# Twelve adaptive rows in a sparse attention stage: at which marks VectorE adds them

### What does this kernel compute?

```python
def second_block(x, c, positions, ada_w, ada_b, ...):
    cond = jax.nn.silu(c.astype(F32))
    ...
        mod = jnp.einsum('bd,sde->sbe', cond, ada_w[i].astype(F32)) + ada_b[i][:, None, :].astype(F32)
        shift, scale, gate = jnp.split(mod.astype(x.dtype), 3, axis=-1)
...
def nsa_mixer(u_q, u_kv, u_g, qk_gain, cmp_pe, cmp_w1, cmp_w2):
    q = rms_norm(u_q.reshape(b, s, g, hpg, d), qk_gain[0])
    k_c = rms_norm(nsa_compress(kv[:, :, 0], cmp_pe[0], cmp_w1[0], cmp_w2[0]), qk_gain[1])
    v_c = nsa_compress(kv[:, :, 1], cmp_pe[1], cmp_w1[1], cmp_w2[1])
    ...
        p_c = jax.nn.softmax(s_c, axis=-1) * jnp.any(ok_c, axis=-1)[:, None].astype(f32)
        o_c = jnp.einsum('bghqc,bcgd->bqghd', p_c.astype(v_c.dtype), v_c)
        ...
        p_s = jax.nn.softmax(s_s, axis=-1)
        o_s = jnp.einsum('bghqk,bgqkd->bqghd', p_s.astype(v_sel.dtype), v_sel)
        ...
        p_w = jax.nn.softmax(s_w, axis=-1)
        o_w = jnp.einsum('bghqk,bkgd->bqghd', p_w.astype(v_wb.dtype), v_wb)
        o = gb[:, :, 0, :, :, None] * o_c + gb[:, :, 1, :, :, None] * o_s + gb[:, :, 2, :, :, None] * o_w
```

### What was edited?

The marks at which the twelve rows are added are other numbers. Two of twelve stood ahead of the units and ten between them; now all twelve stand ahead of the units. The fetches follow, since each is placed 0.1 behind the add that frees its buffer.

```diff
         at_unit = lambda i: 51 + 3.4 * i
-        add_at = [44, 48.6] + [at_unit(i) + 3.95 for i in (0, 1, 3, 4, 6, 7, 9, 10, 11, 12)]
+        add_at = [1.5, 4, 7, 10, 14, 19, 23, 30, 36.5, 40, 44, 48.6]
```

### What did one profiled run look like?

The page is one execution under the profiler, slowest core; times in us unless marked ns, Lnnn a source line. Parts: engine busy times, 40 slices in busy tenths (PEclk is TensorE's granted clock), DMA queues, the critical chain, the costliest instruction groups (busy, mean ns, idle before and its releaser), DMA issues. The chain is left out here.

```text
span 2221.9 us, 31078 instructions
## 1 busy us (share of the span) xinstructions
PE 2083.8 (94%) x12561; PEld 1578.9 (71%) x12561; DVE 1382.3 (62%) x1953; ACT 825.5 (37%) x1077; POOL 140.2 (6%) x239
## 2 busy tenths in 40 slices
PE   7999988899998888999999899999979999999997
PEld 7887767644433333787888878888867887887886
DVE  6897677511111111567887778877978887768445
ACT  4353244311111110444333554444643443554442
POOL 2000100000000000000111001110000111000000
PEclk9999988999999999999999999999999999999999
DMA  8845543799999999546997449985445995535651
GB/s 296 287 135 181 185 159 108 303 396 420 420 421 420 421 420 420 192 152 198 380 355 241 134 134 347 352 304 162 136 139 173 370 349 198 160 116 193 199 183 64
DMA packets 288529, 567.87 MB, mean 256 GB/s; under 512 B 68352, under 2 KB 181504, under 8 KB 263808
## 3 DMA queue, kind: packets, MB, share of 16 engines
q1 hardware_dynamic: 267392, 490.31, 61.9%
q0 software_dynamic: 20992, 75.54, 9.2%
HBM read 564.71 MB, written 1.05 MB: 255 GB/s over the span
## 5 line engine op out<-in xcount | busy, mean ns | idle before, releaser
L324 PE MATMUL ps<-st_hi,sb_h_hi 128*128 128x512 f32 (+1 forms) x728 | 272.9, 375 | 10.2 <-DVE sb_h_lo L1202 4.6
L326 PE MATMUL ps<-st_hi,sb_h_lo 128*128 128x512 f32 (+1 forms) x728 | 265.0, 364 | 0.0
L325 PE MATMUL ps<-st_lo,sb_h_hi 128*128 128x512 f32 (+1 forms) x728 | 264.6, 363 | 0.0
L1882 PE MATMUL ps<-es_raw,moe_hg 128*64 128x512 f32 x904 | 225.1, 604 | 12.4 <-DMA es_raw<-in_w_expert_gate_dram 9.2
L324 PE MATMUL ps<-ring_hi,sb_h_hi 128*128 128x512 f32 (+1 forms) x504 | 191.2, 379 | 3.6 <-DVE sb_h_lo L847 2.1
L326 PE MATMUL ps<-ring_hi,sb_h_lo 128*128 128x512 f32 (+1 forms) x504 | 188.0, 373 | 0.0
L325 PE MATMUL ps<-ring_lo,sb_h_hi 128*128 128x512 f32 (+1 forms) x504 | 187.8, 373 | 0.0
L296 DVE TENSOR_TENSOR st_lo<-ring_raw,st_hi 128x2048 fp32r<-128x2048 f32 (+1 forms) x66 | 148.9, 2256 | 41.8 <-ACT st_hi L286 41.7
L296 DVE TENSOR_TENSOR st_lo<-st_raw,st_hi 128x2048 fp32r<-128x2048 f32 x64 | 146.4, 2288 | 30.3 <-ACT st_hi L286 30.3
L324 PEld LDWEIGHTS ps<-st_hi,sb_h_hi 128*128 128x128 f32 x728 | 139.2, 191 | 35.4 <-issue 10.0
L1882 PEld LDWEIGHTS ps<-es_raw,moe_hg 128*64 128x64 f32 x904 | 70.4, 138 | 125.3 <-issue 123.6
(11 more groups left out here) (764 smaller groups left out, 4167.0 us busy)
## 6 DMA issues: line engine op xcount, KB each, us to landing
t_aw<-in_ada_w_dram POOLq DMA_DIRECT2D x144, 512.0 KB, 6.5
es_raw<-in_w_expert_up_dram SPq DMA_DIRECT2D x58, 1024.0 KB, 26.5
es_raw<-in_w_expert_gate_dram SPq DMA_DIRECT2D x55, 1024.0 KB, 26.1
es_raw<-in_w_expert_down_dram SPq DMA_DIRECT2D x55, 1024.0 KB, 26.7
st_raw<-in_ffn_w_in_dram SPq DMA_DIRECT2D x90, 512.0 KB, 5.9
ring_raw<-in_ffn_w_in_dram SPq DMA_DIRECT2D x86, 512.0 KB, 6.1
ring_raw<-in_ffn_w_out_dram SPq DMA_DIRECT2D x23, 1024.0 KB, 7.3
st_raw<-in_ffn_w_out_dram SPq DMA_DIRECT2D x21, 1024.0 KB, 7.8
```

What stands on the lines that cost most here:

```text
L324: pe.matmul(out, a_hi, b_hi, start=start, stop=False, skip_group_check=True)
L325: pe.matmul(out, a_hi, b_lo, start=False, stop=False, skip_group_check=True)
L326: return pe.matmul(out, a_lo, b_hi, start=False, stop=stop, skip_group_check=True)
L1882: last = pe.matmul(ps[h * SL:(h + 1) * SL, bank, :], M.hg[p // 2 % 2][:, kt, at:at + SL], w[h][:, kt - a, :], start=kt == 0, stop=kt == 7, ...
```

### What were the times without the change?

| | before |
|---|---|
| median of three runs | 2220.12 us (2219.04 to 2222.15) |
| span of the profiled execution | 2221.9 us |
| TensorE busy | 2083.8 us (94%) |
| VectorE busy | 1382.3 us (62%) |
| ScalarE busy | 825.5 us (37%) |
| DMA, mean | 256 GB/s |

### What was predicted before the run?

VectorE's order was taken to set the pace in the stage's first third, TensorE among the units. Early delay 9, adds 2 and clock 2, less 6 from the units, made 7 us slower: 2227 us, range 2218 to 2234.

### Faster or slower?

The edit hardly moved the run time (+0.43%).

| | before | after |
|---|---|---|
| median | 2219.7 us (2214.38 to 2223.2, 10 runs) | 2230.22 us (2223.25 to 2234.95, 10 runs) |
| ratio, 95% interval | | 1.0043 (1.0031 to 1.0055) |
| span of the profiled execution | 2221.9 us | 2222.2 us |

The two profiled spans differ by only 0.3 us. They are single executions, so the stage is read here by distances inside it. They count from its first issue on SyncE's queue (at 235.83 us before, 233.71 us after, so 2.1 us apart although nothing has been changed up to there).

What follows compares the result with a forecast made beforehand.

Steps and rivals of the forecast that it cites:

- the first branch product comes 8 to 10 us late: First third of the stage: VectorE's order sets the pace, so the branch product starts 8 to 10 us late, summed as 9.
- the wait for the first row and its add: Start of the stage: the first row lands late, its add ends near 248 to 250 us, a delay of 3 to 5 us.
- four more adds: Ahead of the low parts at 261.93 us, for which TensorE already waited 0.32 us: 4.8 us more delay.
- SyncE's queue, waiting for those adds: Ahead of the first branch product: the queue waits for the early adds and holds weight fetches back; no separate size given.
- Adds among GELU and the compressed keys: Between the first branch product and the units: adds placed there cost about 2 us.
- a lower clock after new gaps: TensorE's clock falls after the new gaps, costing about 2 us.
- The units give 6 us back: Units freed of ten adds: about 4 us of TensorE's idle time, up to 5 us of clock; counted as 6 us.
- the idle term: Among the units: only about 4 us of TensorE's idle time can go when the ten adds leave.
- The other side: Early delay only 5 us, absorbed by TensorE's work; units give 9 us; about 2215 us. Faster by over 0.2%: chance 0.09.

### Why was the prediction right, and where one term was off?

The kernel became slower by 9.5 us (ratio 1.0043, interval 1.0031 to 1.0055; the medians are 2219.7 and 2230.22 us). The forecast was 2227 us, within a range of 2218 to 2234. **The main cause is that the first five adaptive rows are added on VectorE ahead of the work that TensorE's compression and first branch products wait for.** With only these five moved the kernel took 2227.59 us against 2218.96, by the ratio 8.2 us more (1.0037, 1.0021 to 1.0052). With only the other five moved it took 2221.07, 2.0 us more, which is not clear of zero (1.0009, 0.9997 to 1.0020). With all adds at their new places but cut to one of 1024 columns, so that the adaptive sums are left nearly empty and VectorE's time for them is gone, it took 2222.1 us, by the ratio 2.2 us more and not clear of zero either (1.0010, 0.9995 to 1.0024).

- *In the first third of the stage VectorE's order sets the pace, and the first branch product comes 8 to 10 us late.* Right: in the first of two traces of each kernel it came 36.24 us after the stage's start, and 27.47 before; 8.8 us (36.44 and 27.47 in the second).
- *Of it 3 to 5 us are the wait for the first row and its add, 4.8 us four more adds.* Right in size: the piece that had to follow the first add began 4.0 us later (9.18 to 13.17 us), the three next adds bring it to 7.6 (squares, 13.92 to 21.50), the fifth to 8.8. With the twelve adds cut to one column, at the same places and with the same fetches, 4.5 us of the 8.8 stayed. About 3.6 us are the landing of the first row (the piece behind the first add began after 12.30 us of the stage, and after 8.74 with cut adds at the old places), and about 1 us is weights held back. So about half of the early loss is waiting, most of it for a row issued too shortly before its use, and half is VectorE's time. The Trainium skill (VectorE: DVE Perf Modes, the section on the TRN2 errata) gives an fp32 add of two tensors as (N+151)/0.96 ns, 1224 ns for 1024 columns by an estimate from it. The low parts of the weights, which are operations of this kind, take 1.22 to 1.23 us in these traces, as that rule has it; an adaptive add, a multiply and an add in one, took 1.28.
- *SyncE's queue, waiting for those adds, holds weights back too.* Right: after the change TensorE waited 2.76 us for a compression weight that was issued behind seven rows, and the cast of the first branch weight ended 7.3 us later than before. VectorE finished later still, by 1.6 us, so this did not set the time; but it lies so close behind that taking the adds' time off VectorE, with the queue as late as it was, could have won no more than those 1.6 us. What the queue would cost by itself no run here shows.
- *Adds among GELU and the compressed keys cost 2 us, a lower clock after new gaps 2 us.* The first was 1.8 us (8.61 to 10.43 us between two transposes of TensorE). The clock did fall in the first third: its mean granted share was 1.00 in both traces before and 0.95 in both after, and the eight compression matmuls behind the wait of 2.76 us took 3.33 us where such eight take 1.89 at full clock. It cost nothing there, since TensorE still had to wait 1.27 us for VectorE before the branch product. Further on the 2 us did not show as such: TensorE's mean granted clock between the branch product and the units was 0.86 and 0.89 in two traces before, 0.90 and 0.84 in two after. The two terms together were 3.2 us on average of two traces each, with a spread of several us by the clock.
- *The units give 6 us back.* This is the term that was mis-sized: they gave 2.8 us (61.55 and 60.91 us to 59.13 and 57.76). It was counted as all of TensorE's idle time, 4 us, and part of its clock loss, as if both were VectorE's doing. Ten adds out of the units left TensorE 4.9 us of idle time, in both traces, where it had 6.1 and 5.3: 0.8 us less. The other 2.0 us of the 2.8 are shorter busy time (55.44 and 55.62 us before, 54.24 and 52.89 after), at a mean granted clock of 0.94 and 0.97 where it had been 0.91 and 0.92. So the idle term gave a fifth of its size, and most of what came back is clock. And with the twelve adds cut to one column at their old places, so that VectorE had next to nothing of them to do, the units still took 57.56 us with TensorE busy 52.82: by this trace 3.4 to 4.0 us was all there was to win, and the timed runs of that kernel show no gain clear of zero (2219.3 us, ratio 0.9995, 0.9977 to 1.0013). TensorE's wait in front of the second half of the units is there without VectorE's adds too (1.18 us with the adds cut to one column, 1.67 and 0.87 us in the two traces before, 1.25 and 1.24 us after).
- *The other side: the early delay might be absorbed and the units give 9 us.* Neither happened. Nothing between the first branch product and the units absorbed the delay: at the first unit it was 10.2 us in the first pair of traces and 14.0 in the second.

Sum of the terms as measured: 8.9 + 3.2 - 2.8 = 9.3 us, against 7 predicted. The range held. The units gave 3.2 us less than predicted, and the two terms between the branch product and the units came to 0.8 us less, which hid a part of it.

What stays open: in the first pair of traces the spans were equal (2221.9 and 2222.2 us) although the stage took 7.8 us more. The stretch ahead of the change was 2.1 us shorter in that execution of the changed kernel and the one behind the stage 5.3 us (1846.9 to 1841.6 us), with the same instructions; in the seven other traces of this study the latter was 1844.5 to 1849.2 us. Whether a later stage gives a little back or the execution was a quick one isn't settled by this; if the stage's loss is the 9.3 us of the four traces, the timed runs leave room for about a quarter of it to have come back (their interval begins at 6.9 us).

### What carries over to other kernels?

Where side work is woven into an engine's queue, its cost is set by what stands behind it in that queue and by whether its data has landed, not by the engine's busy share of the stretch: five adds at places where TensorE's next work hung on VectorE cost about 8 us, while ten adds of the same kind between the units cost 4 us at most by the traces, with VectorE busy 80 to 90% of the time there. Before work is taken off an engine that looks full, ask how much idle time of the engine that sets the pace it ends; running the kernel with that work cut to one column gives the ceiling (here 3.4 to 4.0 us of the units in one trace, and nothing clear of zero in the timed runs). A row's add should not stand in a queue sooner than its landing time (3.5 us at the least, 6.6 in the median here) after its issue.

### What was not expected of the hardware?

TensorE falls to half its clock (1.2 of 2.4 GHz) around quite short gaps, and how long it stays there differs between executions of one kernel. In front of the first unit of the second half TensorE idles for 1.25 us in one trace of the changed kernel and for 1.24 us in the other. In the first the four transposes behind the gap are slow at once, and the matmuls stay slow (0.63 us for 512 columns against 0.40) until about 354 us, over 6 us:

```profile
347.63 1.11 PE L2850 MATMUL ps<-ident,ns_sc 128*128 128x128 f32 x4 [1.25 <-ACT ns_sc L2999]
...
351.90 0.63 PE L325 MATMUL ps<-ring_lo,fb_h_hi 128*128 128x512 f32 x1
```

In the second the transposes are fast, the fall comes 2 us after them and is over at 359.4 us, after about 3.5 us:

```profile
353.88 0.66 PE L2850 MATMUL ps<-ident,ns_sc 128*128 128x128 f32 x4 [1.24 <-ACT ns_sc L2999]
...
355.93 0.80 PE L324 MATMUL ps<-ring_hi,fb_h_hi 128*128 128x512 f32 x1
...
359.44 0.40 PE L326 MATMUL ps<-ring_hi,fb_h_lo 128*128 128x512 f32 x1
```

In the first trace of the kernel before, the gap was 1.67 us and the matmuls behind it were slow from 340.81 to about 349.4 us. In its second trace the clock had fallen ahead of the gap of 0.87 us: eight matmuls of one unit (L2837) took 1.70 us at 335.50 us, where those of the unit before took 1.16, behind waits of no more than 0.76 us, and the granted clock was 0.50 from 335.9 to 346.1 us. So the gap that stands in front of a slow stretch need not be its cause. Longer gaps differ as well: after 3.12 us of idleness the eight compression matmuls took 1.89 us, as fast as before the change, and with only the first five adds moved, after 3.71 us, 2.96 us. A single trace is therefore worth a few microseconds either way (the stage before the change: 139.15 and 136.12 us), and a term for the clock needs more than one.
